# First modulation of a diffusion trunk in four groups instead of one

### Which function is being tuned?

```python
def trunk_layer(x, cond, lp, l, ctx_cache):
    mod = jax.nn.silu(cond) @ lp['w_ada'] + lp['b_ada']
    mod = mod.reshape(mod.shape[0], 1, N_MOD, D_MODEL)
    sh1, sc1, g1, sh2, sc2, g2, sh3, sc3, g3 = [mod[:, :, i] for i in range(N_MOD)]
    h = rmsnorm(x, lp['norm_ffn1']) * (1 + sc1) + sh1
    x = x + 0.5 * g1 * swiglu(h, lp['ffn1_w1'], lp['ffn1_w3'], lp['ffn1_w2'])
    ...
```

### What does the change do?

The modulation's weights are reordered so that each of the four steps gives shift and scale of two channel blocks. Each step then goes through eviction, columns, coefficients, affine, cast, low part, and the products of its two channel blocks. The four first tiles take these products in an order that is fixed in the program of TensorE. The sums of squares move from GpSimd to VectorE, the weight loads of the first four tiles move between those of the modulation, and the small lambda computation of the attention moves to a later stage. Two of the eight slots for modulation weights lie elsewhere. The four products of one half of a step, which write four different 32-partition strips, are issued one after the other, and a step begins when all its four blocks have landed.

```diff
@@ loads (SyncE)
             for m in range(ADA_FIRST):
                 if m >= HEAD_SLOTS:
-                    sp.wait_ge(head_used, m - HEAD_SLOTS + 1)
+                    sp.wait_ge(head_used, (m - HEAD_SLOTS) // 4 + 1)
                 sp.dma_start(head_raw[m % HEAD_SLOTS], w_ada[m]).then_inc(head_in[m % HEAD_SLOTS], 16)
-                if m in (7, 11):
-                    load(m // 4 - 1, w_main[m // 4 - 1])
-            load(2, w_main[2])
+                if m in (3, 7):
+                    load(m // 2 - 1, w_main[m // 2 - 1])
+                    load(m // 2, w_main[m // 2])
...
@@ norm (ScalarE)
                 act.preload_act_table(ACT.Silu)
-                head_evict(1)
-                split(0)
-                head_evict(2)
-                split(1)
-                head_evict(3)
-                split(2)
-                act.wait_ge(head_coef, 1)
-                for c in range(C):
-                    affine(p, c)
-                    if c == 2:
-                        split(p.n0 + AHEAD)
+                for q in range(4):
+                    head_evict(q)
+                    if q == 0:
+                        split(0)
+                        split(1)
+                    act.wait_ge(head_coef, q + 1)
+                    affine(p, 2 * q)
+                    affine(p, 2 * q + 1)
+                    if q < 2:
+                        split(q + 2)
@@ norm (VectorE)
-                for c in range(C):
-                    scaled(c)
-                dve.wait_ge(head_done, 1)
-                dve.tensor_copy(mod[:, 0:ADA_FIRST, :], ps_br[:, 0:2 * ADA_FIRST].rearrange("p (a g) -> p a g", g=2)).then_inc(head_mod, 1)
-                scale_and_shift(p)
-                dve.tensor_copy(tiny[:, 30:31], modb[:, 1, 0, 0:1]).then_inc(head_coef, 1)
-                split(AHEAD - 1)
-                for c in range(C):
+                def head_scale(q):
+                    dve.wait_ge(head_done, q + 1)
+                    cs = slice(2 * q, 2 * q + 2)
...
+                    link(dve.tensor_tensor(modb[:, 0, cs, :], col[:, 1], b_sc, ALU.add))
+                    dve.scalar_tensor_tensor(coef[:, 0, cs, :], modb[:, 0, cs, :], 1.0, w, ALU.add, ALU.mult)
+                    dve.tensor_tensor(modb[:, 1, cs, :], col[:, 0], b_sh, ALU.add).then_inc(head_coef, 1)
+
+                def cast(c):
                     dve.wait_ge(h_ready, c + 1)
                     dve.tensor_copy(h_hi[:, c, 0:T], h_f[:, c, :]).then_inc(h_hi_ready, 1)
...
+                for c in range(1, C):
+                    dve.wait_ge(sq_ready, c + 1)
+                    ins = dve.tensor_tensor(sq[:, 0, :], sq[:, 0, :], sq[:, c, :], ALU.add)
...
+                reciprocal_root()
+                split(0)
+                dve.wait_ge(rstd_ready, 1)
+                scaled(0)
+                scaled(1)
+                head_scale(0)
+                split(1)
+                for q in range(4):
+                    if q < 3:
+                        scaled(2 * q + 2)
+                        scaled(2 * q + 3)
+                    cast(2 * q)
+                    cast(2 * q + 1)
+                    if q < 2:
+                        split(q + 2)
+                    if q < 3:
+                        head_scale(q + 1)
@@ head_modulation (TensorE)
-                    for k in range(2):
+                for k in range(2):
+                    for i in range(4):
                         last = pe.matmul(ps_att[32 * i:32 * i + 32, q, :], c_pad[:, 2 * i + k, :],
-                                         head_raw[m % HEAD_SLOTS][:, 512 * k:512 * k + 512], start=k == 0, stop=k == 1)
-                    last.then_inc(head_used, 1)
+                                         head_raw[(4 * q + i) % HEAD_SLOTS][:, 512 * k:512 * k + 512], start=k == 0, stop=k == 1)
+                last.then_inc(head_used, 1)
@@ norm (TensorE)
                 if k == 0:
                     pe.wait_ge(consts_in, 32)
+                    square_sums(k)
                     head_modulation(0)
-                    head_modulation(1)
-                    square_sums(k)
+                    rstd(k)
                     pe.wait_ge(pick_ready, 1)
                     head_columns(0)
+                    head_blocks(0, (0, 1))
+                    head_modulation(1)
+                    head_columns(1)
+                    head_blocks(1, (0, 1))
+                    head_blocks(0, (2, 3))
                     head_modulation(2)
-                    rstd(k)
-                    head_columns(1)
+                    head_blocks(1, (2, 3))
+                    head_columns(2)
+                    head_blocks(2, (0, 1))
                     head_modulation(3)
-                    head_columns(2)
+                    head_blocks(2, (2, 3))
                     head_columns(3)
+                    head_blocks(3, (0, 1, 2, 3))
...
-            def first_blocks(p, norm=None):
+            def head_blocks(q, tiles):
+                pe.wait_ge(h_lo_ready, 2 * q + 2)
+                for j in tiles:
+                    if q == 0:
+                        ready(j)
+                    tile(j, h_hi, h_lo, C, T, only=(2 * q, 2 * q + 1))
```

More of the change, by code:

```diff
@@ L401, in build @@
         f_inv = pr[:, :, :].rearrange("p a t -> p (a t)")[:, 0:512].rearrange("p (g c) -> p g c", g=2)
-        head_raw = [areaG[:, 1024 * i:1024 * (i + 1)] for i in range(6)] + [areaM[:, 1024 * i:1024 * (i + 1)] for i in range(2)]
+        head_raw = [areaG[:, 1024 * i:1024 * (i + 1)] for i in range(6)] + [areaO[:, 2048:3072], areaE[:, 2048:3072]]
         head_rows = areaE[:, 0:2048].rearrange("p (q k) -> p q k", q=4)
@@ L441, in build @@
         pad_zero, head_used, head_row = sem("pad_zero"), sem("head_used"), sem("head_row")
-        pick_ready, head_done, head_mod, head_coef = sem("pick_ready"), sem("head_done"), sem("head_mod"), sem("head_coef")
+        pick_ready, head_done, head_sum, head_coef = sem("pick_ready"), sem("head_done"), sem("head_sum"), sem("head_coef")
         sq_sum = sem("sq_sum")
@@ L570, in _ @@
                 if m >= HEAD_SLOTS:
-                    sp.wait_ge(head_used, m - HEAD_SLOTS + 1)
+                    sp.wait_ge(head_used, (m - HEAD_SLOTS) // 4 + 1)
                 sp.dma_start(head_raw[m % HEAD_SLOTS], w_ada[m]).then_inc(head_in[m % HEAD_SLOTS], 16)
-                if m in (7, 11):
-                    load(m // 4 - 1, w_main[m // 4 - 1])
-            load(2, w_main[2])
-            at, wide = 3, 0
-            for n in range(3, N_TILES):
+                if m in (3, 7):
+                    load(m // 2 - 1, w_main[m // 2 - 1])
+                    load(m // 2, w_main[m // 2])
+            at, wide = RING, 0
+            for n in range(RING, N_TILES):
                 if n in WIDE:
@@ L585, in _ @@
                     load_rows(rows_at[n])
-                if n == 3:
+                if n == RING + 2:
                     sp.dma_start(areaO[:, 0:2048], c_rep).then_inc(rows_in, 16)
-                if n == RING:
+                if n == RING + 2:
                     sp.dma_start(kk[:, K_EARLY:K_COLS], consts[:, K_EARLY:K_COLS]).then_inc(tables_in, 16)
@@ L621, in head_evict @@
             def head_evict(q):
-                act.wait_ge(head_used, 4 * q + 4)
+                act.wait_ge(head_used, q + 1)
                 act.activation(head_rows[:, q, :], ps_att[:, q, :], ACT.Copy).then_inc(head_row, 1)
@@ L673, in norm @@
                         x_square(c, None)
-                    act.wait_ge(lam_dot, 1)
-                    act.activation(tiny[:, 4:8], tiny[:, 0:4], ACT.Exp).then_inc(lam_exp, 1)
-                    head_evict(0)
                     act.preload_act_table(ACT.Sqrt)
@@ L777, in mix @@
                             link(act.activation(rate, rate, ACT.Exp))
+                            if l == 0:
+                                act.wait_ge(lam_dot, 1)
+                                act.activation(tiny[:, 4:8], tiny[:, 0:4], ACT.Exp).then_inc(lam_exp, 1)
                         if q:
@@ L900, in modulation @@
             def modulation(l, v, slot):
[L902 to L906, removed]
+                dve.wait_ge(ada_done, N_MOD * C * l + C * (v + 1) - ADA_FIRST)
                 b = vv[:, V_BADA + N_MOD * C * l + C * v:V_BADA + N_MOD * C * l + C * (v + 1)].unsqueeze(2).broadcast_to([P, C, 2])
@@ L990, in reciprocal_root @@
                                       ALU.mult).then_inc(diag_ready, 1)
[L992 to L1001, removed]
                 def scaled(c):
@@ L1006, in norm @@
                 if p.which == 3:
+                    reciprocal_root()
+                    dve.wait_ge(rstd_ready, 2)
                     for c in range(C):
@@ L1009, in norm @@
                     return
-                for c in range(C):
-                    scaled(c)
-                dve.wait_ge(head_done, 1)
-                dve.tensor_copy(mod[:, 0:ADA_FIRST, :], ps_br[:, 0:2 * ADA_FIRST].rearrange("p (a g) -> p a g", g=2)).then_inc(head_mod, 1)
```

(66 more changed lines are left out.)

### What did one profiled run look like?

The page is one execution under the profiler, slowest core; times in us unless marked ns, Lnnn a source line. Parts: engine busy times, 40 slices in busy tenths (PEclk is TensorE's granted clock), DMA queues, the critical chain, the costliest instruction groups (busy, mean ns, idle before and its releaser), DMA issues.

```text
span 1994.4 us, 29004 instructions
## 1 busy us (share of the span) xinstructions
PE 1925.7 (97%) x10984; PEld 1840.1 (92%) x10984; DVE 1447.7 (73%) x2429; ACT 790.9 (40%) x1317; POOL 284.5 (14%) x247
## 2 busy tenths in 40 slices
PE   7999999999989999999999999989999899999998
PEld 4999998888879999999999999978878899999998
DVE  4898888568765568888888888876787555774444
ACT  4323235334552353232453333542445324533333
POOL 3301014210002021010231110322000111110002
PEclk9999999999999999999999999999999999999999
DMA  8777664232222356656466666432323233643332
GB/s 324 277 242 241 222 201 147 96 98 93 93 72 76 112 174 193 214 190 219 162 244 193 199 197 212 143 132 82 112 67 106 79 98 102 204 149 127 125 120 82
DMA packets 82831, 310.08 MB, mean 155 GB/s; under 512 B 9460, under 2 KB 10922, under 8 KB 81952
## 3 DMA queue, kind: packets, MB, share of 16 engines
q1 hardware_dynamic: 80064, 298.77, 45.2%
q0 software_dynamic: 2656, 9.85, 1.5%
HBM read 305.70 MB, written 2.88 MB: 155 GB/s over the span
## 4 chain that ended last, share of the span: by engine, by line
PE 86%; DVE 8%; ACT 3%; issue 1%; DMA 0%; POOL 0%; SPq 0%; DVEq 0%; ACTq 0%; POOLq 0%
PE bank L1461 48%; PE ps_att L1461 28%; PE ps_br L1461 2%; DVE lo L879 2%; PE ps_att L1477 1%; ACT hi L614 1%; DVE areaG L1304 1%; PE ps_o L1745 1%; DVE tiny L1257 1%; PE ps_att L1727 1%; PE ps_att L1718 1%; DVE areaE L1288 1%; ACT pr L810 1%; PE ps_att L1659 1%; DMA areaG<-w_ada 0%
## 5 line engine op out<-in xcount | busy, mean ns | idle before, releaser
L614 ACT ACTIVATE hi<-raw 128x1024 fp32r<-128x1024 f32 (+1 forms) x396 | 431.3, 1092 | 600.9 <-PE bank L1461 335.2
L879 DVE TENSOR_TENSOR lo<-raw,hi 128x1024 fp32r<-128x1024 f32 (+1 forms) x396 | 519.2, 1313 | 88.5 <-ACT hi L614 87.8
L1461 PE MATMUL bank<-h_hi,hi 128*128 128x384 f32 (+1 forms) x1536 | 536.0, 349 | 15.6 <-issue 7.3
L1461 PE MATMUL bank<-h_lo,hi 128*128 128x384 f32 (+1 forms) x1536 | 520.5, 339 | 0.0
L1461 PE MATMUL bank<-h_hi,lo 128*128 128x384 f32 (+1 forms) x1536 | 520.2, 339 | 0.0
L1461 PEld LDWEIGHTS bank<-h_hi,hi 128*128 128x128 f32 x1536 | 291.8, 190 | 41.9 <-issue 29.7
L1461 PEld LDWEIGHTS bank<-h_lo,hi 128*128 128x128 f32 x1536 | 292.0, 190 | 1.0
L1461 PEld LDWEIGHTS bank<-h_hi,lo 128*128 128x128 f32 x1536 | 291.7, 190 | 0.0
L1461 PE MATMUL ps_att<-h_hi,hi 128*128 128x386 f32 (+1 forms) x736 | 248.7, 338 | 1.0 <-DVE lo L879 1.0
L1461 PE MATMUL ps_att<-h_hi,lo 128*128 128x386 f32 (+1 forms) x736 | 248.3, 337 | 0.0
L1461 PE MATMUL ps_att<-h_lo,hi 128*128 128x386 f32 (+1 forms) x736 | 248.3, 337 | 0.0
(11 more groups left out here) (256 smaller groups left out, 2492.2 us busy)
## 6 DMA issues: line engine op xcount, KB each, us to landing
raw<-w_main SPq DMA_DIRECT2D x332, 512.0 KB, 4.1
areaM<-w_ada SPq DMA_DIRECT2D x132, 512.0 KB, 3.5
raw<-w_fused SPq DMA_DIRECT2D x64, 640.0 KB, 3.9
areaG<-w_ada SPq DMA_DIRECT2D x12, 512.0 KB, 9.2
areaO<-c_rep SPq DMA_DIRECT2D x3, 1024.0 KB, 6.2
areaE<-bias POOLq DMA_DIRECT2D x2, 1024.0 KB, 6.3
x<-x_in SPq DMA_DIRECT2D x1, 1536.0 KB, 7.2
y_out<-areaM SPq DMA_DIRECT2D x8, 192.0 KB, 1.9
```

Of the source, the lines that this page charges most:

```text
L614: act.activation(hi[:, slot, 0:width(base)], raw[:, slot, 0:width(base)], ACT.Copy).then_inc(hi_ready, 1)
L879: dve.tensor_tensor(lo[:, slot, 0:w], raw[:, slot, 0:w], hi[:, slot, 0:w].bitcast(F32), ALU.subtract).then_inc(lo_ready, 1)
L1461: last = pe.matmul(dst, wt[:, slot, w], ac[:, c, 0:cols], start=c == 0 and k == 0, stop=c == chunks - 1 and k == 2)
```

### How fast was the old version?

| what | value |
|---|---|
| median of three executions | 1997.18 us (1996.08 to 2001.2) |
| profiled execution, span | 1994.4 us |
| TensorE matmul busy | 1925.7 us (97%) |
| VectorE busy | 1447.7 us (73%) |
| ScalarE busy | 790.9 us (40%) |
| GpSimd busy | 284.5 us (14%) |
| first product of a weight tile | 39.78 us |
| DMA rate from 20 to 34 us | 410 to 418 GB/s |

### What did the forecast say?

The first four weight tiles were taken to bound the start; from 27 us, products, modulation, columns and round trips summed to a fifth tile at 71.3 against 58.4 us, 12.9 us later, giving 2009 us, range 2002 to 2014.

### Did it help?

Run time went up by 0.94%.

The changed kernel takes 2017.3 us (median; 2016.34 to 2018.07) against 1997.43 us for the kernel before beside it: 1.0094 times as long, with a 95% interval of 1.0082 to 1.0106. That is 19.9 us slower, in the direction that was forecast and beyond the range of 2002 to 2014 us. The profiled execution's span is 2016.3 us, TensorE is busy for 1927.2 us of it (1925.7 before), so its busy time hardly grew; where the time went is read from the first 80 us.

The account below looks back on a forecast made before the run.

Parts of the forecast that it names:

- one round trip per group: First four tiles: after each group's columns TensorE waits for both blocks' low parts; estimated 4.6 us, against 3.6 us before.
- The clock: Behind each wait the granted clock stands at 0.5 and 12 products take 3.7 us; at full clock 0.17 us each.
- the sum that leads to the fifth tile: TensorE's stretches from first tile product at 27 us to fifth tile at 71.3 against 58.4, or 12.9 us later.
- first product of a tile: TensorE starts the first weight tile at 27 us, 13 us earlier than in the kernel before.
- from there to group 1's first product: 12 products 3.7 us; modulation 1, eviction, columns and round trip 8.3 us; reaching 39 us.
- to group 2's first product: 24 products 5.7 us, modulation 1.7, 12 products 2.1, columns and round trip 5; reaching 53.5 us.
- to group 3's first product: Same as the stretch to group 2 with 12 products fewer: 12.1 us, reaching 65.6 us.
- to the fifth tile: The last 24 products of the first four tiles take 5.7 us, ending at 71.3 us.
- The start: From squares' end at 12.8 us, group 0's products, eviction, splits, scaled blocks, affine, cast, low part: about 14 us.
- The slow products: On TensorE behind each wait, 12 products at granted clock 0.5 take 3.7 us.
- Columns and round trip: Before the products of groups 2 and 3, TensorE's columns plus the wait for low parts: 5 us each.
- The case named for a faster end: Four column groups side by side, round trips about 2 us, weights' arrival sets pace: near 1989 us; chance of faster 0.07.

### Why the direction was right and the size too small

**The main cause.** The changed kernel is 19.9 us slower because TensorE, which works in order, comes to the products of groups 1, 2 and 3 right after their columns and stands idle for 4.30 us each time, until ScalarE, VectorE and GpSimd have made the low parts; the products behind each wait then run at half the clock (granted 0.50 to 0.59). The start that comes 11.1 us earlier is nearly used up by 10.3 us of modulation and columns that now lie between the products instead of ahead of them; the three waits (12.9 us) and the slower products (6.4 us) are the loss: 18.5 of the 19.9 us are there at the fifth tile. With nothing but the order of TensorE's program changed and all else of the change kept, so that products of earlier groups or the next group's modulation lie in those waits, the kernel took 1996.48 us instead of 2017.3, the time of the kernel before (0.9992, interval 0.9982 to 1.0002). With one of the three waits put back into that order it took 2000.28 us, with the same 4.3 us idle, and its fifth tile started 6.4 us later than without that wait.

**Right: the mechanism and the direction.** The forecast named one round trip per group that nothing fills, with slow products behind it, and put the fifth tile 12.9 us later than before for a time of 2009 us. A round trip was put at 4.6 us and measured 4.30. The clock was right as well: with the waits filled by spare products the granted clock stayed at 1.00 and the time fell by 6.9 us to 2010.38, with the waits still in place. Of the slow products the Trainium skill says as much (TensorE: Matmul & The Clock Gate, the table under "Why this matters for your kernels": idle gaps between bursts of matmuls drop the clock to half); the trace agrees, with a mean of 0.55 to 0.79 within the idle 4.30 us and 0.50 to 0.59 behind them.

**Wrong: the size.** The step that failed is the sum that leads to the fifth tile: it has the right waits, but each of its stretches was put too small, the start and the one to group 3 most. The fifth tile came at 76.75 us and not at 71.3:

| term of the sum | forecast us | measured us |
|---|---|---|
| first product of a tile | 27 | 28.66 |
| from there to group 1's first product | 12 | 12.78 |
| to group 2's first product | 14.5 | 15.01 |
| to group 3's first product | 12.1 | 13.82 |
| to the fifth tile | 5.7 | 6.48 |

- The start: about 14 us were counted from 12.8 us, the end of the squares in the kernel before, to the first product; it came after 15.9 us. GpSimd's two low parts of group 0 took 2.97 us together, where those of the later groups took 1.00 us each, beside a split of VectorE that itself took 1.65 us instead of 1.22; that is 1.0 of the 1.7 us.
- The slow products: 3.7 us for 12 was read from one case before, where the clock came back at the twelfth product. Behind two of the four waits all 12 were slow and took 4.13 and 4.14 us. The last 24 products took 6.48 us because the first 4.90 us of them were slow. The modulation behind slow products began slow too: that of group 3 took 2.2 us where 1.7 was counted (that of group 2, at full clock, 1.9).
- Columns and round trip were put at 5 us and took 5.25 (0.95 and 4.30), in groups 2 and 3 alike.
- The term for group 3 was also added up wrongly: its own parts, 3.7, 1.7, 2.1 and 5 us, make 12.5 and not 12.1.

The way from the sum to the time lost another 1 us: 12.9 us later than 1997.2 us is 2010.1 us and not 2009.

**Wrong: that the shift passes unchanged to the end.** The forecast counted nothing behind the fifth tile. The shift of 18.5 us there became 19.9 us in the medians. Where the rest arises isn't settled: in the profiled pair the shift was 19.2 us at the next norm's sums (340.31 against 321.14 us), 18.4 us early in the mixing stage (382.5 against 364.1) and 21.3 us late in it (611.2 against 589.9), where the granted clock was 0.96 for one stretch of 40 us that had 1.00 before, but that is one execution of each.

The same shows in the other direction: the program with only TensorE's order changed reached the fifth tile 4.6 us earlier than the kernel before (53.61 against 58.25 us), the next norm's sums 2.5 us earlier, and ended only about 1.5 us earlier. It has a wait of TensorE of 1.6 us for GpSimd, at 112 us, that the kernel before doesn't have. With GpSimd's addition of the mask to the attention tables put later, so that it no longer lies beside a split of VectorE (1.23 us instead of 3.65), that wait is gone, the stretch from the fifth tile to the sums took 263.0 us instead of 265.1, and the whole 1993.79 us (0.9986 of the kernel before; 0.9976 to 0.9995). The intervals of the two programs overlap, and in the kernel before the addition holds up VectorE too (4.83 us instead of 1.22) without such a wait behind it, so this part is pointed to, not shown.

**The case named for a faster end did not come, though half of it was true.** It was that the four strips of a modulation step run side by side and the round trips shrink to about 2 us, so that the arrival of the weights sets the pace. The four strips do run side by side: 16 modulation matmuls took 1.92 us at full clock. But the round trips stayed at 4.30 us instead of 2, and they set the pace, not the arrival of the weights: in two of the three waits the DMA engines were idle.

### What carries over to other kernels?

Cutting a stage into groups so that products can start early turns one round trip through the other engines into one per group; on an engine that works in order each is paid in full unless the program puts independent work between the producer and the consumer. So write the schedule skewed by one group (the next group's first step ahead of this group's products), and before building it, walk the in-order program and add up for each wait what lies in front of it. An earlier start is no gain by itself: here 10.3 of its 11.1 us were work that had only moved behind the first product, and three waits of 4.30 us came on top. Idle time of TensorE has a second price in the slow products behind it (some 7 of the 20 us here). A bare wait of this length cost about one and a half times itself: 4.29 us of idle time put back alone moved the fifth tile by 6.4 us. Waits of other lengths were not measured.

### What did the runs show that was not expected?

- Issuing the four strips' products one after the other made a step of the modulation more than twice as fast: 16 matmuls in 1.92 us, against 4.13 us (from 23.76) and 4.85 us (from 29.46) for two steps of the kernel before, which finishes one strip first. In the last 7 of these, 2.73 us, they go singly, 0.39 us each. The granted clock was 1.00 in all three steps. The Trainium skill (TensorE: Matmul & The Clock Gate, Part 3 on packing small matmuls) says that matmuls on different column strips of the array run at the same time; the rows agree. That the order of issue decides how many do so is likely but not shown alone: the changed step also waits until all its four blocks have landed.
- A two-input operation on VectorE can stand still beside GpSimd: with all modulation ahead of the products, the split of 128x1024, 1.22 us alone, took 4.22 us beside GpSimd's addition of 128x2048 (54.88 to 58.68 us) and ended 1.1 us after it. In the changed kernel a split took 4.08 us beside the same addition and again ended 1.1 us after it. The Trainium skill (SBUF — State Buffer, "Who interferes with whom") says that such an instruction contends with a GpSimd instruction that reads SBUF and waits for it whole; the end at 59.78 us (55.56 and 4.22), about one split after GpSimd's, agrees.
